# The experts' weight matrices in transfers of 2 MB, and the two-expert set moved from the end to the middle

### What is the reference?

```python
y = jnp.zeros_like(xt)
for e in range(N_EXPERTS):                      # 32
    he = jax.nn.silu(xt @ w_gate[e]) * (xt @ w_up[e])   # (256,1024) @ (1024,512), twice
    y = y + combine[:, e:e + 1] * (he @ w_down[e])      # (256,512) @ (512,1024)
return y.reshape(B, T, D)
```

### Which lines change?

Gate, up and down matrices of a set are now waited for, and their homes given back, as whole matrices: an expert's matrix is one transfer of 2 MB (16 KB of each partition), and its two halves stand next to each other. The first set's down matrix in part, the second set's gate matrices, and the last set's up and down matrices still come in parts. The set of two experts is the sixth (t = 5), so that it goes through the same code as the others, and its separate buffers and its separate down products at the end are gone. The last set is a set of three; its up matrices come by halves, and of its down products the second output half's first part now stands ahead of the first half's addition to the sums. The routing's keys and weights are written in two runs around set 5.

```diff
-            def load_unit(n):
-                for x in range(len(members(n // 6))):
-                    load_piece(n, x)
-
-            for n in range(RING - 1):
-                sp.wait_ge(proj_mm, 3 * n + 3)
-                load_unit(n)
+            def load(m, t, j, a=0, b=2 * PIECE):
+                sp.dma_start(matrix_cols(m, j, a, b), (wg_d, wu_d, wd_d)[m][expert(members(t)[j]), :, a:b]).then_inc(matrix_full[m], 16)
+
+            def load_set(m, t):
+                for j in range(len(members(t))):
+                    load(m, t, j)
+
+            for n in range(5):
+                sp.wait_ge(proj_mm, 2 * n + 2)
+                load(n // 3, 0, n % 3)
...
-            for n in (*range(8, 6 * LAST + 4), *range(6 * PAIR, 6 * PAIR + 4)):
-                sp.wait_ge(unit_used[n % 6], n // 6)
-                load_unit(n)
-            for u in range(2):
-                sp.wait_ge(unit_used[u], SETS)
-                for j, k in enumerate(members(PAIR)):
-                    sp.dma_start(piece_cols(6 * PAIR + u, j, 0, PIECE), wd_d[expert(k), :, u * PIECE:(u + 1) * PIECE]).then_inc(unit_full[u], 16)
+            for n in range(4, 3 * LAST + 1):
+                sp.wait_ge(unit_used[2 * (n % 3) + 1], n // 3)
+                load_set(n % 3, n // 3)
+            sp.wait_ge(up_done, LAST)
+            for half, arrives in enumerate((matrix_full[1], end_full[3])):
+                for j, e in enumerate(members(LAST)):
+                    a = half * PIECE
+                    sp.dma_start(matrix_cols(1, j, a, a + PIECE), wu_d[expert(e), :, a:a + PIECE]).then_inc(arrives, 16)
...
                 for u in (u0, u0 + 1):
-                    n = 6 * t + u
-                    pe.wait_ge(unit_full[u], arrived(n))
+                    m = u // 2
+                    if u == u0:
+                        pe.wait_ge(matrix_full[m], arrived(m, t))
+                    if (t, u) == (LAST, 3):
+                        pe.wait_ge(end_full[3], 48)
...
+            pe.wait_ge(routed, 1)
+            for t in range(SETS):
+                steps = experts(t)
+            pe.wait_ge(y_k, 2 * LAST)
+            pe.wait_ge(end_full[0], 48)
+            last_down(0, 0, FC, steps)
+            pe.wait_ge(end_full[1], 48)
+            last_down(1, 0, 2, steps)
+            pe.wait_ge(pwt_k, SETS)
+            pe.wait_ge(y_k, 2 * LAST + 1)
+            scatter_end(0)
+            pe.wait_ge(end_full[2], 48)
+            last_down(1, 2, FC, steps)
+            pe.wait_ge(y_k, 2 * LAST + 2)
+            scatter_end(1)
```

More of the change, by code:

```diff
@@ L68 @@
 SETS = TRIPLES + 1
+PAIR = 5
+LAST = SETS - 1
 ROUTES = 8 + N_EXPERTS
@@ L74, with triple, arrived @@
 RING = 4
-UNITS = 6 * SETS
+def triple(t):
+    return t if t < PAIR else t - 1
 def members(t):
-    return range(3 * t, 3 * t + 3) if t < TRIPLES else range(3 * TRIPLES, N_EXPERTS)
+    if t == PAIR:
+        return range(3 * TRIPLES, N_EXPERTS)
+    j = triple(t)
+    return range(3 * j, 3 * j + 3)
 def expert(k):
     return k % N_COARSE * PER_GROUP + k // N_COARSE
-def arrived(n):
-    return sum(16 * len(members(t)) for t in range(n // 6 + 1)) + (48 if n % 6 < 2 and n >= 6 else 0)
+def arrived(m, t):
+    return 16 * (sum(len(members(i)) for i in range(t + 1)) + (9 if m == 0 and t else 0) + (1 if m == 2 else 0))
 def xg_count(t, q):
@@ L211, in build_layer @@
         s_out = sem("s_out")
-        unit_full = [sem(f"unit_full{u}") for u in range(6)]
-        end_full = sem("end_full")
+        matrix_full = [sem(f"matrix_full{m}") for m in range(3)]
+        end_full = [sem(f"end_full{k}") for k in range(4)]
         unit_used = [sem(f"unit_used{u}") for u in range(6)]
@@ L421, in build_layer, with home, matrix_cols, chosen_cols @@
         junk = w(0, 2)
[L422 to L436, removed]
+        def home(m):
+            return (ring, 6 * m * PIECE) if m < 2 else (spread, FAR)
+        def matrix_cols(m, x, a, b):
+            t, o = home(m)
+            return t[:, o + 2 * x * PIECE + a:o + 2 * x * PIECE + b]
+        def chosen_cols(m, steps, a, b):
+            t, o = home(m)
             return t[:, bass.ds(steps + (o + a), b - a)]
@@ L481, in _ @@
             sp.dma_start(wo[:, 6:8, :], wo_d[:, 6:8, :]).then_inc(s_wout, 16)
-            load_unit(RING - 1)
+            load(1, 0, 2)
             sp.wait_ge(mg_sq, 3)
@@ L492, in _ @@
             sp.wait_ge(wo_mm, 8)
-            load_unit(RING)
-            load_piece(RING + 1, 0)
+            load(2, 0, 0)
+            load(2, 0, 1)
             sp.wait_ge(logit_mm, 2)
-            load_piece(RING + 1, 2)
+            load(2, 0, 2, PIECE, 2 * PIECE)
             sp.wait_ge(x2c_kept, 2)
-            load_piece(RING + 1, 1)
+            load(2, 0, 2, 0, PIECE)
             for u in range(2):
+                a = u * PIECE
                 sp.wait_ge(half_used, u + 1)
                 for j in range(3):
-                    load_piece(6 + u, j, 0, PIECE // 2)
+                    load(0, 1, j, a, a + PIECE // 2)
@@ L503, in _ @@
                 sp.wait_ge(unit_used[u], 1)
                 for j in range(3):
-                    load_piece(6 + u, j, PIECE // 2, PIECE)
-            for n in (*range(8, 6 * LAST + 4), *range(6 * PAIR, 6 * PAIR + 4)):
-                sp.wait_ge(unit_used[n % 6], n // 6)
-                load_unit(n)
-            for u in range(2):
-                sp.wait_ge(unit_used[u], SETS)
-                for j, k in enumerate(members(PAIR)):
-                    sp.dma_start(piece_cols(6 * PAIR + u, j, 0, PIECE), wd_d[expert(k), :, u * PIECE:(u + 1) * PIECE]).then_inc(unit_full[u], 16)
@@ L513, in _ @@
[L513 to L518, removed]
+                    load(0, 1, j, a + PIECE // 2, a + PIECE)
@@ new lines, in _ @@
+            for n in range(4, 3 * LAST + 1):
[6 more added lines that the diff above has]
+                    sp.dma_start(matrix_cols(1, j, a, a + PIECE), wu_d[expert(e), :, a:a + PIECE]).then_inc(arrives, 16)
+            sp.wait_ge(down_done, LAST)
@@ L519, in _ @@
+            for k, (half, c0, c1) in enumerate(((0, 0, 4), (1, 0, 2), (1, 2, 4))):
+                for j, e in enumerate(members(LAST)):
+                    sp.dma_start(matrix_cols(2, j, half * PIECE + c0 * 512, half * PIECE + c1 * 512).rearrange("p (c d) -> p c d", d=512),
+                                 wd_rows[expert(e), :, c0:c1, half * 512:(half + 1) * 512]).then_inc(end_full[k], 16)
             sp.wait_ge(routed, 2)
@@ L1043, in gates_first @@
                 for j in range(4):
-                    if j % 2 == 0:
-                        pe.wait_ge(unit_full[j // 2], 48)
+                    if j == 0:
+                        pe.wait_ge(matrix_full[0], arrived(0, 0))
                     pe.wait_ge(xg_kept, j + 1)
                     for c in (2 * j, 2 * j + 1):
-                        a = c % 4 * 512
+                        a = c * 512
                         for k in range(4):
                             rows = slice(TILE * k, TILE * k + TILE)
-                            wt = chosen_cols(j // 2, steps, a, a + 512) if k == 0 else piece_cols(j // 2, k - 1, a, a + 512)
+                            wt = chosen_cols(0, steps, a, a + 512) if k == 0 else matrix_cols(0, k - 1, a, a + 512)
                             m_ = mm(gB[rows, :], xg[:, c, rows], wt, start=c == 0, stop=c == DC - 1, tile_position=(0, TILE * k))
@@ L1055, in gates_first, with scatter @@
                         gather_first(j + 2)
-            def scatter(weights, first=False):
+            def scatter(first=False):
                 for tb in range(TB):
                     for n in range(2):
-                        mm(ps[2 * tb + n], weights[:, tb * P:(tb + 1) * P], Yb[:, n * 512:(n + 1) * 512],
+                        mm(ps[2 * tb + n], PWT[:, tb * P:(tb + 1) * P], Yb[:, n * 512:(n + 1) * 512],
                            start=first, stop=False, skip_group_check=True)
@@ L1083, in products @@
                             c = (u - u0) * (4 if u < 4 else 2) + cc
-                            a = cc * 512 if u < 4 else cc * 1024 + half * 512
+                            a = (u - u0) * PIECE + (cc * 512 if u < 4 else cc * 1024 + half * 512)
                             lhs, last = (xg, DC - 1) if u < 4 else (hT, FC - 1)
-                            if t < TRIPLES:
+                            if t != PAIR:
                                 for k in range(4):
                                     rows = slice(TILE * k, TILE * k + TILE)
-                                    wt = chosen_cols(n, steps, a, a + 512) if k == 0 else piece_cols(n, k - 1, a, a + 512)
+                                    wt = chosen_cols(m, steps, a, a + 512) if k == 0 else matrix_cols(m, k - 1, a, a + 512)
                                     m_ = mm(out_bank[rows, :], lhs[:, c, rows], wt, start=c == 0, stop=c == last, tile_position=(0, TILE * k))
@@ L1093, in products @@
                                     rows = slice(2 * TILE * k, 2 * TILE * k + 2 * TILE)
```

(66 more changed lines are left out.)

### Where does the old version spend its time?

How to read it: one execution, slowest core, us unless ns; L and a number is a source line. 1 busy time by engine, 2 the same in 40 slices (tenths; PEclk the granted TensorE clock), 3 DMA queues, 4 the chain that set the end, 5 groups by cost and what they waited for, 6 DMA issues and landing times.

```text
span 686.8 us, 10144 instructions
## 1 busy us (share of the span) xinstructions
PE 559.8 (81%) x4294; PEld 281.8 (41%) x4294; DVE 226.2 (33%) x427; ACT 112.0 (16%) x191; POOL 23.4 (3%) x66
## 2 busy tenths in 40 slices
PE   3999999688999999877677786687769767868884
PEld 3888887445455543423123231141232312314221
DVE  7899678977867310101001010010010100101103
ACT  2323524215404100100001000000010000000103
POOL 2052000000001000000000000000000000000000
PEclk9999999889999899999899998988998989989999
DMA  8944040046107699999999999999999999999992
GB/s 345 421 192 184 3 184 28 6 185 245 63 27 292 258 418 422 419 422 421 421 422 421 420 420 423 421 420 422 421 420 423 421 420 423 420 419 422 419 378 93
DMA packets 36589, 223.32 MB, mean 325 GB/s; under 512 B 4800, under 2 KB 4928, under 8 KB 12096
## 3 DMA queue, kind: packets, MB, share of 16 engines
q1 hardware_dynamic: 36544, 222.66, 79.3%
HBM read 221.59 MB, written 1.05 MB: 324 GB/s over the span
## 4 chain that ended last, share of the span: by engine, by line
SPq 47%; PE 35%; DVE 8%; DMA 7%; issue 2%; ACT 1%; DVEq 0%; ACTq 0%
SPq L462 47%; PE banks L678 12%; PE banks L1090 4%; DMA ring<-in_w_up 4%; PE banks L893 4%; DMA ring<-in_w_down 2%; PE banks L802 1%; DMA ring<-in_w_in 1%; PE banks L771 1%; PE banks L1031 1%; PE banks L1052 1%; PE banks L1060 1%; PE banks L1161 1%; PE banks L1094 1%; PE banks L1039 1%
## 5 line engine op out<-in xcount | busy, mean ns | idle before, releaser
L1090 PE MATMUL banks<-ring,spread 128*32 x1216 | 166.4, 699 | 71.3 <-DMA ring<-in_w_up 28.8
L1090 PEld LDWEIGHTS banks<-ring,spread 128*32 128x32 f32 x1216 | 42.4, 125 | 194.0 <-issue 194.0
L1957 DVE TENSOR_TENSOR spread<-col,spread 128x256 f32<-128x256 f32 x22 | 9.3, 421 | 214.6 <-PE banks L1090 198.3
L1090 PE MATMUL banks<-spread 128*32 (+1 forms) x576 | 66.8, 608 | 15.0 <-DMA spread<-in_w_down 9.2
L678 PE MATMUL banks<-xs,ring 128*128 128x256 f32 x320 | 71.8, 381 | 0.0
L678 PEld LDWEIGHTS banks<-xs,ring 128*128 128x128 f32 x320 | 60.1, 190 | 10.5 <-issue 2.6
L1994 DVE TENSOR_TENSOR spread<-banks,spread 128x512 f32<-128x512 f32 x11 | 11.7, 1059 | 141.5 <-PE banks L1090 133.9
L1090 PEld LDWEIGHTS banks<-spread 128*32 128x32 f32 x576 | 18.1, 111 | 57.7 <-issue 57.7
L1406 ACT COPY spread<-banks 128x512 f32<-128x512 f32 x20 | 11.7, 586 | 170.0 <-PE banks L1031 170.0
L1060 PE MATMUL banks<-spread,lxp 128*128 128x512 f32 x72 | 33.3, 605 | 0.0
L1031 PE MATMUL banks<-spread,sml 128*128 128x128 f32 x160 | 31.9, 281 | 0.0
(11 more groups left out here) (410 smaller groups left out, 566.7 us busy)
## 6 DMA issues: line engine op xcount, KB each, us to landing
ring<-in_w_up SPq DMA_DIRECT2D x64, 1024.0 KB, 26.4
ring<-in_w_gate SPq DMA_DIRECT2D x58, 1024.0 KB, 26.8
spread<-in_w_down SPq DMA_DIRECT2D x57, 1024.0 KB, 26.6
ring<-in_w_in SPq DMA_DIRECT2D x11, 1024.0 KB, 18.1
ring<-in_w_gate SPq DMA_DIRECT2D x12, 512.0 KB, 7.4
ring<-in_w_down SPq DMA_DIRECT2D x4, 1024.0 KB, 11.3
spread<-in_w_out SPq DMA_DIRECT2D x1, 3072.0 KB, 11.2
spread<-in_w_down SPq DMA_DIRECT2D x6, 512.0 KB, 9.7
```

The costliest lines, as they stand in the source:

```text
L1090: m_ = mm(out_bank[rows, :], lhs[:, c, rows], wt, start=c == 0, stop=c == last, tile_position=(0, TILE * k))
L1957: return tt(dst.rearrange("p b (x s) -> p b x s", x=4), iota32.unsqueeze(1).unsqueeze(1).broadcast_to([P, TB, 4, TILE]), rt[:, 128:224].re ...
```

### How long did it take before?

| what | value |
|---|---|
| time, median of 3 | 684.63 us |
| the profiled execution: its time, its span | 688.56 us, 686.8 us |
| TensorE busy, share of the span | 559.8 us, 81% |
| ScalarE, VectorE busy | 112.0 us, 226.2 us |
| bytes moved, mean rate over the span | 223.32 MB, 325 GB/s |
| up matrices: transfers, KB each, us from issue to landing | 64, 1024.0, 26.4 |
| chain of waits: queue of SyncE, TensorE | 47%, 35% |

### What did the forecast say?

The prediction took the kernel to be bound by the transfer of the experts' weights from 240 us to about 669 us. 1 us by the rate and 1.2 us by the end took 684.6 to 682.4 us, range 679.0 to 685.6 us.

### Faster or slower?

New time over old: 0.9893, so faster.

The changed kernel takes 678.45 us (median of 8, 676.48 to 683.5); the kernel before, in its 8 runs beside it, 684.96 us (684.58 to 688.0). The ratio is 0.9893 with a 95% interval of 0.9862 to 0.9924 (the two medians alone give 0.9905): about 1% faster.

The account below looks back on a forecast made before the run.

Parts of the forecast that it names:

- The bound: From 240 us to about 669 us the experts' weight transfers bind the kernel; only their rate or a queue gap matters.
- The rate: In the middle, going to 16 KB rows adds 1 GB/s, or 1 us over some 400 us.
- The end: Without the two experts' work there, the last down products run as they land, ending 0.6 to 2 us earlier.
- The rival: Homes returned late: queue short after second set's gates and around sixth set, 687 us; chance of over 0.2% slower 0.16.
- The sum: Whole kernel: 1 us by the rate and 1.2 us by the end, 684.6 - 2.2 = 682.4 us.

### Why was the prediction wrong?

**The main cause.** The expert weights now come in rows of 16 KB of each partition instead of 8 KB, hence in packets twice as long, and the 16 DMA engines, which are busy without a break for two thirds of the time, move 427.7 instead of 421.2 GB/s (bytes of the packets that begin between 300 and 600 us). For the 163.6 MB that come in such packets behind the pause that follows the routing, that is 388.4 us less 382.5 us, 5.9 us; the stretch from the restart of the transfers behind that pause to the last load went from 440.2 to 434.0 us. With the change kept whole but for the rows, which were put back to 8 KB, the time went back to 685.04 us, a ratio of 0.9992 (0.996 to 1.0025) to the kernel before, and the stretch to 440.2 us.

**The bound: right.** It was said that the transfers set the time from 240 us on, and that the middle can change only by the rate or by a gap. Both came so. The DMA share (busy share of the 16 DMA engines) stayed at 1.00 to 1.01 in windows of 20 us from 260 to 640 us, no gap came from homes given back by whole matrices, nor at the short set.

**The rate: the step that failed.** It was said that 2 KB rows move 387, 4 KB rows 419 and 8 KB rows 421 GB/s, that a further doubling gives less than the last step of 2 GB/s, "say 1 GB/s, or 1 us". It gave 6.5 GB/s and 6.2 us (5.9 us by the rate, 0.3 us not accounted for). That a step is smaller than the one before it was right, and the size of the step before was wrong: the 419 was read from a window of 5 us, 12 us after the transfers had restarted, where the DMA share stood at 1.04. The same window in a second trace of the same kernel reads 413, and with 4 KB rows throughout, 300 us of steady transfer moved 409 GB/s. So the last step was 12 GB/s, not 2.

The rates with 4, 8 and 16 KB rows, from 300 us of steady transfer each, then lie on one line. Sixteen engines at 409.1, 421.2 and 427.7 GB/s give 160.2, 311.2 and 612.9 ns for a packet of 4, 8 and 16 KB: the doublings add 151.0 and 301.7 ns, twice as much the second time, and 9.2 to 9.5 ns are left over that a packet costs whatever its length. Two packets of 8 KB into one of 16 KB thus saves 9.5 ns, which over 9,984 packets and 16 engines is the 5.9 us. The 387 GB/s with 2 KB rows fits the line (84.7 ns, 75.5 below the 4 KB packet) but comes from windows of 3 us, which read 378 to 391 there. Put on a line with the 421 alone, the 387 would have given 427 GB/s.

The Trainium skill bears on the slope, on its page "DMA: Bandwidth & Descriptors". In the section "Where 436 GB/s comes from" it puts the ceiling of the 16 SBUF ports at 435.2 GB/s. The slope of 301.7 ns for 8 KB is 434.4 GB/s on 16 engines, which agrees.

**The end: no gain of its own was shown.** 0.6 to 2 us were expected because TensorE, and no transfer, carries the end before: without the two experts' work there, the last down products would run as they land. They did. The last product ended 3.0 us after the last load before (676.2 and 673.2 us) and 2.5 and 2.7 us after it in two traces of the change; from the last load to the end of the span it went from 13.6 and 13.4 us to 12.6 and 13.6 us. That is some 0.4 us, below the low bound and less than the 1.0 us by which the two traces of the change differ. With the new order and 8 KB rows the last product ended 3.7 and 2.6 us after the last load in two kernels: against the old order's 3.0 us no gain. It is the new rate that makes the order count. In the kernel before with 16 KB rows the last product came 4.9 us after the last load, and the stretch behind that load took 15.2 us. Quicker transfers made the two-expert set at the end dearer, by about 2 us, and the new order takes that away. This tie between the two parts of the change wasn't in the forecast.

**The rival: fell.** 687 us was the time if homes given back later, by whole matrices, left the queue of transfers short. There were no gaps.

**The sum.** 1 us by the rate and 1.2 us by the end were forecast. The stretch of the transfers gave 6.2 us and the end about 0.4 us; the medians differ by 6.51 us (684.96 and 678.45). That these agree so closely is in part luck, as the interval of the ratio runs from 5.2 to 9.5 us. The 12.0 us between the two profiled spans is not the measure: 4.8 us of it lie ahead of the restart, which came at 228.0 to 228.9 us in the three traces in which TensorE's clock had stood at half for 10.2 or 13.6 us by then, at 231.2 and 231.5 us in two with 17.0 us, and at 232.9 to 233.1 us in three with 20.4 us, whatever the order or the rows.

### What carries over to other kernels?

Where the DMA engines are busy without a break, their rate is set by a fixed cost for each packet, and steady windows with different row lengths give it; take windows of tens of us in steady transfer, not one of 5 us behind a pause. Lay out the destination so that a row that is contiguous in memory stays contiguous in a partition: what counted here was the row's length (421 GB/s with 8 KB rows, in transfers of 1 MB and mostly of 2 MB alike), and the number and size of the transfers did not. When the transfers get quicker, look again at what stands at the very end, as work that was hidden behind the last loads may now carry it.

### What did the runs show of the hardware?

- A DMA packet took 9.2 to 9.5 ns and 36.8 ns for each 1,000 bytes, worked out from the rates with rows of 4, 8 and 16 KB: 409, 421 and 428 GB/s on 16 engines. Rows of 2 KB, in windows of 3 us, read 387 (378 to 391).
- Transfers of 64 partitions moved 217 GB/s where those of 128 moved 428, at the same row length and with all 16 engines shown as busy. The busy share alone doesn't show such a loss; the time of a packet does (1,217 and 616 ns).
- The stretches in which TensorE's clock stands at half fall at different moments in executions of one program, and add up to different times. Ahead of the restart of the transfers they came to 10.2 to 20.4 us in eight traces; with 10.2 or 13.6 us the restart came at 228.0 to 228.9 us, with 20.4 us at 232.9 to 233.1 us. The changed kernel's eight times spread over 7.0 us, although its transfers took 434.0 and 434.1 us in two traces; that the clock makes all of this spread wasn't shown.
